# Prologue reordered, both layers written out, router products in column groups, one semaphore per gather

**Trace summary.** How to read it: one execution, slowest core, us unless ns; L and a number is a source line. 1 busy time by engine, 2 the same in 40 slices (tenths; PEclk the granted TensorE clock), 3 DMA queues, 4 the chain that set the end, 5 groups by cost and what they waited for, 6 DMA issues and landing times.

```text
span 1480.6 us, 15563 instructions
## 1 busy us (share of the span) xinstructions
PE 1370.9 (93%) x4961; PEld 762.0 (51%) x4962; DVE 694.4 (47%) x1611; ACT 483.5 (33%) x1283; POOL 87.8 (6%) x123
## 2 busy tenths in 40 slices
PE   5999999998999979999799999999899997999992
PEld 2544544665546654444345445466655566544440
DVE  3263698986624341112033539988673344211112
ACT  4434623554224301111153346255532432111110
POOL 1100000000000021000020000000000001101002
PEclk9999999998999989999999999999899998999996
DMA  9681310004113147999762120100211133599965
GB/s 321 261 349 57 114 57 1 1 1 171 44 71 114 54 180 280 342 380 371 260 232 92 57 106 9 57 1 1 106 66 58 57 114 139 200 392 343 343 255 198
DMA packets 92345, 231.49 MB, mean 156 GB/s; under 512 B 8368, under 2 KB 10992, under 8 KB 92272
## 3 DMA queue, kind: packets, MB, share of 16 engines
q1 hardware_dynamic: 70688, 159.18, 29.8%
q0 software_dynamic: 17728, 65.06, 11.2%
q10 hardware_dynamic: 3856, 6.35, 1.3%
HBM read 186.52 MB, written 44.04 MB: 156 GB/s over the span
## 4 chain that ended last, share of the span: by engine, by line
PE 88%; DVE 5%; issue 3%; ACT 2%; DMA 1%; POOL 0%; DVEq 0%; POOLq 0%; SPq 0%; ACTq 0%
PE bank L623 61%; PE bank L767 6%; PE bank L630 4%; PE bank L787 3%; PE bank L734 3%; PE bank L893 3%; PE bank L656 2%; PE bank L1014 2%; PE bank L823 1%; PE bank L731 1%; PE bank L903 1%; DVE AR L1828 1%; PE bank L813 0%; PE bank L1045 0%; ACT JUNK L1131 0%
## 5 line engine op out<-in xcount | busy, mean ns | idle before, releaser
L623 PE MATMUL bank<-ring,HT 128*128 128x512 f32 (+1 forms) x1088 | 460.5, 578 | 10.8 <-DVE QT L2131 3.9
L623 PEld LDWEIGHTS bank<-ring,HT 128*128 128x128 f32 x1088 | 202.8, 190 | 235.2 <-issue 217.1
L623 PE MATMUL bank<-ring,XC 128*128 128x512 f32 x256 | 119.8, 608 | 0.9 <-issue 0.9
L2122 DVE TENSOR_TENSOR QT<-KT,bank 128x256 f32<-128x256 f32 x32 | 13.5, 421 | 226.5 <-ACT KT L1435 226.5
L623 PE MATMUL bank<-AR,QT 128*128 128x512 f32 x256 | 115.6, 594 | 1.6 <-DVE QT L2131 1.0
L767 PE MATMUL bank<-HT,ring 128*128 128x512 f32 x192 | 91.8, 601 | 0.0
L1435 ACT ACTIVATE KT<-bank 128x256 f32<-128x256 f32 x32 | 12.3, 383 | 225.2 <-PE bank L623 225.2
L1443 ACT ACTIVATE HT<-bank 128x512 f32<-128x512 f32 x64 | 38.2, 597 | 105.7 <-PE bank L623 105.7
L623 PEld LDWEIGHTS bank<-AR,QT 128*128 128x128 f32 x256 | 46.2, 191 | 49.6 <-issue 48.1
L623 PEld LDWEIGHTS bank<-ring,XC 128*128 128x128 f32 x256 | 46.9, 195 | 45.3 <-issue 45.3
L1944 DVE TENSOR_TENSOR X<-X,bank 128x512 f32<-128x512 f32 x32 | 22.0, 687 | 85.9 <-PE bank L623 85.9
(11 more groups left out here) (286 smaller groups left out, 2012.5 us busy)
## 6 DMA issues: line engine op xcount, KB each, us to landing
ring<-in_w_gu SPq DMA_DIRECT2D x32, 2048.0 KB, 12.1
AR<-in_w_dn SPq DMA_DIRECT2D x32, 1024.0 KB, 15.0
ring<-in_w_in SPq DMA_DIRECT2D x12, 2048.0 KB, 8.4
expert_outputs<-HT POOLq DMA_DIRECT2D x32, 512.0 KB, 6.5
XC<-expert_tokens POOLq DMA_DIRECT2D x28, 512.0 KB, 7.5
expert_tokens<-SC POOLq DMA_DIRECT2D x6, 2048.0 KB, 23.5
ring<-in_w_out SPq DMA_DIRECT2D x4, 2048.0 KB, 8.1
ring<-in_x_wk SPq DMA_DIRECT2D x2, 2048.0 KB, 10.8
```

What stands on the lines that cost most here:

```text
L623: last = nc.tensor.matmul(bank, a, b, start=n == 0, stop=n == len(pairs) - 1)
```

**Old kernel.**

| What | us |
|---|---|
| median of 3 runs | 1480.29 (1479.15 to 1481.89) |
| the profiled execution | 1482.13, span 1480.6 |
| TensorE (PE) busy | 1370.9 (93%) |
| VectorE (DVE) busy | 694.4 (47%) |
| ScalarE (ACT) busy | 483.5 (33%) |
| share of PE in the chain that ended last | 88% |
| last gather, from its issue at 1468.00 to its landing | 5.75 |

**Task.**

```python
for l in range(DEPTH):                       # DEPTH = 2, 512 tokens, width 1024, 256 memory rows
    h = rms_norm(x, norm_mix[l])
    u = h @ w_in[l]
    ...                                      # recurrence and sparse attention, rotary angles from positions
    x = x + jnp.concatenate([o_a, o_b], axis=-1) @ w_out[l]
    h = rms_norm(x, norm_x[l])
    m = rms_norm(mem, norm_mem[l])
    x = x + memory_cross_attention(h, m, ...)
    h = rms_norm(x, norm_ffn[l])
    x = x + hierarchical_moe(h, ...)

def hierarchical_moe(h, w_rg, b_rg, w_re, b_re, w_gu, w_dn):
    g_logits = (t @ w_rg).astype(f32) + b_rg.astype(f32)         # 4 groups
    e_all = jnp.einsum('nd,dge->nge', t, w_re).astype(f32) + b_re.astype(f32)   # 4 experts in each
    ...                                      # best group, its two best experts, SwiGLU, weighted sum
```

**Patch.** The norm vectors are loaded by four DMAs each on the queues of SyncE and ScalarE, not by eight of GpSimd's, which takes over three small loads. TensorE turns the memory before the norm vectors, VectorE copies them out before its rotary work, and ScalarE makes the scaled memory copies of layer 0 before it issues the load of the tokens and computes the exponentials and sines. The loop over the layers becomes Python's. The router's products have the weights stationary, 32 columns at a time, in four column groups of the array, and a product with a sum of identity blocks adds the four parts and turns them. Each gather has a semaphore of its own.

```diff
-    out += pair("pxT", 3) + halves("xx", 2) + [("px", 3)] + halves("hfT", 1) + halves("xx", 3)
-    return out + halves("hfT", 2) + halves("hfT", 3) + [("rt",), ("rank",)]
+    out += pair("pxT", 3) + halves("xx", 2) + [("px", 3)] + halves("hfT", 1) + [("xx", 3, 0)] + halves("hfT", 2)
+    out += [("xx", 3, 1), ("rp", 0), ("rp", 1), ("rp", 2)] + halves("hfT", 3) + [("rp", 3)]
+    return out + [("rt",), ("rank",)]
...
-        gathered = [sem1(f"gathered{t}") for t in range(T)]
+        gathered = [[sem1(f"gathered{t}{n}") for n in range(ACTIVE)] for t in range(T)]
...
+        def gain_loads(engine, l):
+
+            for g in range(4):
+                at = (l * 4 + g) * K
+                engine.dma_start(GAIN_ROWS[at:at + K, :].rearrange("k (j n) -> k j n", n=K),
+                                 gain_v[l, :, :, g * K:(g + 1) * K]).then_inc(gains_in, 16)
...
-            sp.dma_start(pos, positions).then_inc(consts_in, 16)
-            sp.dma_start(ROT[:, 0:DH // 2 + IDX_DIM // 2 + 2 * N_EXPERTS], freqs.partition_broadcast(P)).then_inc(consts_in, 16)
-            sp.dma_start(lb_all, lb_raw).then_inc(consts_in, 16)
+            sp.wait_ge(gains_clear, 1)
+            gain_loads(sp, 0)
...
-            pe.wait_ge(gains_in, DEPTH * 4 * 16)
-            nc.tensor.transpose(banks[BANKS - 1][:, 0:P], GAIN_ROWS, idn).then_inc(gains_turned, 1)
             pe.wait_ge(table_in, 16)
-            with pe.Fori(0, DEPTH) as L:
+            for L in range(DEPTH):
                 state = {"n": 0}
-                extra_before = pe.value_load(table[0:1, bass.ds(L + TAB_BEFORE, 1)], min_val=0, max_val=DEPTH * MAX_EXTRA)
+                extra_before = 0 if L == 0 else pe.value_load(table[0:1, bass.ds(L + TAB_BEFORE, 1)], min_val=0, max_val=DEPTH * MAX_EXTRA)
...
+                if L == 0:
+                    pe.wait_ge(gains_in, DEPTH * 4 * 16)
+                    nc.tensor.transpose(banks[BANKS - 1][:, 0:P], GAIN_ROWS, idn).then_inc(gains_turned, 1)
...
                 def router(t):
+
                     emptied(pe, sem, "hfT", t, 1)
-                    return group(banks[at % BANKS][:, t * N_ROUTE:(t + 1) * N_ROUTE],
-                                 [(HT[:, k, t * P:(t + 1) * P], wr_sb[:, k, :]) for k in range(K)])
+                    bank = open_bank("rp", t)
+                    for n in range(2):
+                        for j in range(4):
+                            k = 4 * n + j
+                            last = nc.tensor.matmul(bank[32 * j:32 * j + 32, 0:P],
+                                                    router_sb[:, k * N_ROUTE:k * N_ROUTE + 32],
+                                                    HT[:, k, t * P:(t + 1) * P], start=n == 0, stop=n == 1)
+                    close(last)
...
+                bank = open_bank("rt")
+                for t in range(T):
+                    emptied(pe, sem, "rp", t)
+                    last = nc.tensor.matmul(bank[:, t * N_ROUTE:(t + 1) * N_ROUTE], PARTS_T[:, t, :], sum4,
+                                            start=True, stop=True)
+                close(last)
...
+            act.wait_ge(gains_clear, 1)
+            for l in range(1, DEPTH):
+                gain_loads(act, l)
...
-            act.dma_start(X, x.rearrange("b (t p) d -> p (b t) d", p=P)).then_inc(x_loaded, 16)
...
+            def angles():
+
+                act.dma_start(X, x.rearrange("b (t p) d -> p (b t) d", p=P)).then_inc(x_loaded, 16)
+                act.wait_ge(ropes, 1)
+                own0.done(nc.scalar.activation(lb_all, lb_all, ACT.Exp))
+                act.wait_ge(ropes, 2)
+                own0.done(nc.scalar.activation(KIN[:, :, 0:96], KIN[:, :, 0:96], ACT.Sin))
+                own0.done(nc.scalar.activation(HT[:, 0:T, 0:96], HT[:, 0:T, 0:96], ACT.Sin))
+                act.preload_act_table_set("natural_log_exp_and_others")
...
+                if L == 0:
+                    angles()
...
                 def second(t):
+                    dve.wait_ge(gathered[t][1], L * 16 + 16)
                     dve.wait_ge(first_added, L * T + t + 1)
...
                 for t in range(T):
-                    dve.wait_ge(gathered[t], L * (ACTIVE * 16) + ACTIVE * 16)
+                    dve.wait_ge(gathered[t][0], L * 16 + 16)
```

More of the change, by code:

```diff
@@ L204 @@
 PRODUCTS = products()
-ON_VECTOR = ("hT", "hxT", "hfT", "f", "q", "lv", "dS", "lg", "pv", "xa", "xo", "pxT", "xx", "rt", "rank")
+ON_VECTOR = ("hT", "hxT", "hfT", "f", "q", "lv", "dS", "lg", "pv", "xa", "xo", "pxT", "xx", "rp", "rt", "rank")
 def emptied_by(name):
@@ L478, in hybrid_block @@
         KI = SC[:, 0, 0:T * N_KI].rearrange("p (t n) -> p t n", t=T)
-        wr_sb = sb("wr_sb", [K, N_ROUTE])
+        router_sb = sb("wr_sb", [K * N_ROUTE + 32 - N_ROUTE])
+        wr_sb = router_sb[:, 0:K * N_ROUTE].rearrange("p (k n) -> p k n", k=K)
+        sum4 = JUNK[:, 192:192 + N_ROUTE]
+        PARTS_T = ROT.rearrange("p (t i) -> p t i", t=T)
         banks = [ctx.enter_context(nc.psum_tensor(f"bank{n}", [P, 512], F32))[:, :] for n in range(BANKS)]
         block = ctx.enter_context(nc.Block())
+        gain_v = colparams.rearrange("l (k j) n -> l k j n", k=K)
+        def gain_loads(engine, l):
[3 more added lines that the diff above has]
+                                 gain_v[l, :, :, g * K:(g + 1) * K]).then_inc(gains_in, 16)
         @block.sync
@@ L506, in _ @@
             sp.wait_ge(table_in, 16)
-            with sp.Fori(0, DEPTH) as L:
-                extra_before = sp.value_load(table[0:1, bass.ds(L + TAB_BEFORE, 1)], min_val=0, max_val=DEPTH * MAX_EXTRA)
+            for L in range(DEPTH):
+                extra_before = 0 if L == 0 else sp.value_load(table[0:1, bass.ds(L + TAB_BEFORE, 1)], min_val=0, max_val=DEPTH * MAX_EXTRA)
                 def sources(name):
@@ L931, in router @@
                     emptied(pe, sem, "hfT", t, 1)
-                    return group(banks[at % BANKS][:, t * N_ROUTE:(t + 1) * N_ROUTE],
-                                 [(HT[:, k, t * P:(t + 1) * P], wr_sb[:, k, :]) for k in range(K)])
+                    bank = open_bank("rp", t)
[6 more added lines that the diff above has]
+                    close(last)
                 def ffn_transposes(t):
-                    emptied(pe, sem, "xx", t, 1)
-                    row_transposes("hfT", t, X)
+                    for n in range(2):
+                        emptied(pe, sem, "xx", t, n)
+                        transposes(("hfT", t, n), [X[:, t, (4 * n + k) * P:(4 * n + k + 1) * P] for k in range(4)])
                 queries_x(0)
@@ L966, in _ @@
                 project_x(2 * T - 2)
+                ffn_transposes(2)
                 project_x(2 * T - 1)
-                at = PRODUCTS.index(("rt",))
-                emptied(pe, sem, *PRODUCTS[at - BANKS])
                 router(0)
@@ L973, in _ @@
                 pe.sem_inc(w_used, 1)
-                ffn_transposes(2)
+                router(2)
                 ffn_transposes(3)
-                router(2)
-                open_bank("rt")
-                close(router(3))
+                router(3)
+                bank = open_bank("rt")
[4 more added lines that the diff above has]
+                close(last)
                 pe.wait_ge(sem["chosen"], 1)
@@ L1111, in _ @@
             act.dma_start(masks_in, masks).then_inc(masks_loaded, 16)
-            act.dma_start(X, x.rearrange("b (t p) d -> p (b t) d", p=P)).then_inc(x_loaded, 16)
             own0.need()
[L1114 to L1119, removed]
+            def angles():
[6 more added lines that the diff above has]
+                act.preload_act_table_set("natural_log_exp_and_others")
             act.wait_ge(table_in, 16)
-            with act.Fori(0, DEPTH) as L:
-                extra_before = act.value_load(table[0:1, bass.ds(L + TAB_BEFORE, 1)], min_val=0, max_val=DEPTH * MAX_EXTRA)
+            for L in range(DEPTH):
+                extra_before = 0 if L == 0 else act.value_load(table[0:1, bass.ds(L + TAB_BEFORE, 1)], min_val=0, max_val=DEPTH * MAX_EXTRA)
                 own = Own(act, sem["act_own"])
@@ L1125, in _ @@
                 act.wait_ge(consts_in, 3 * 16)
-                act.preload_act_table_set("natural_log_exp_and_others")
+                if L:
+                    act.preload_act_table_set("natural_log_exp_and_others")
                 def squares(src, scale, dst, junk):
@@ L1184, in _ @@
                 for t in range(T):
+                    if L == 0 and t == 0:
+                        act.wait_ge(x_loaded, 16)
                     act.wait_ge(combined, L * T + t + 1)
@@ L1466, in _ @@
             pool.wait_ge(gains_clear, 1)
[L1467 to L1472, removed]
+            pool.dma_start(pos, positions).then_inc(consts_in, 16)
+            pool.dma_start(ROT[:, 0:DH // 2 + IDX_DIM // 2 + 2 * N_EXPERTS], freqs.partition_broadcast(P))\
+                .then_inc(consts_in, 16)
+            pool.dma_start(lb_all, lb_raw).then_inc(consts_in, 16)
```

(35 more changed lines are left out.)

**Predicted.** TensorE, busy 93% of the span and carrying 88% of the chain of waits, was taken as the bound. From 1480.3 us, minus 6, 4, 0.5, 0.5 and 2.3 gave about 1467 us, range 1461 to 1474 us.

**Effect.** Change in run time: -1.4%.

The changed kernel takes 1458.45 us (1457.75 to 1458.99) against 1479.72 us, a ratio of 0.9858 with an interval of 0.9844 to 0.9872. In a second session it took 1458.95 us against 1480.46 (0.9859, 0.9839 to 0.9880). The two profiled executions lie 24.4 us apart: 1480.6 and 1456.2 us of span.

What follows compares the result with a forecast made beforehand.

Steps and rivals of the forecast that it cites:

- The start: First key product of the memory, at 21.64 us before: would begin at 14 to 17 us, limited by its weights; minus 6 us.
- The seam of the layers: TensorE's 8.89 us wait ahead of layer 1: about half, semaphore hand-over, stays; jump back and code refetch go; minus 4 us.
- register sums: Layer 0: fewer of them give perhaps 0.5 us.
- The router: Last tiles' router products, 3.75 us for two before: one tile in four column groups instead; minus 0.5 us in all.
- The price without overlap: Router's last tile, column groups running one after another: a loss of 2.5 us a layer.
- The price with overlap: Router's last tile, column groups overlapping: a gain of about 1 us a layer.
- The end: Behind the last gather: one VectorE add instead of three of 1.2 to 1.28 us; minus 2.3 us.

**Why the prediction had the direction right and the size too small.**

**The cause.** The kernel got 21.3 us faster because TensorE, which carries 88% of the chain, lost waits and work in three places. In the traces before and after, the start is 5.3 us shorter, the router stretches of both layers together 6.3 us, and the way from the first expert product to layer 1's first key product, with the wait where the layers meet, 7.7 us: 19.3 us in all. With the old start put back alone the kernel took 4.9 us more by its ratio, with the old router 6.4 us more (in the traces of both, layer 0 also ran 2.4 and 2.7 us longer at half clock), and the kernel before with nothing but its layers written out took 10.1 us less, of which the trace puts 7.7 there. The fourth part, a semaphore for each gather, is worth too little to be told by the times. The rest, as far as the traces show it, lies in stretches behind the recurrence that ran at half clock in the one and not in the other.

**The start: right.** The forecast was that the first key product would start at 14 to 17 us and not at 21.64, limited by the landing of its weights, for 6 us. It started at 16.78, released by exactly those weights. The size, 6 us, was 1 us too high: the product came at the late end of its range, 4.9 us earlier than before, and at the turns of the keys the changed kernel is ahead by 5.3 us of its predecessor and by 4.9 of itself with the old start. With the 32-byte pieces ahead of them the weights were issued at 5.96 us, where three traces with the old start have 4.13 to 5.41, and they landed at 16.8 us, where those have 17.4 to 18.8: the pieces did not hold them up. One reading of the rows was short: between the norm vectors and the first scaled copy ScalarE made three table loads (at 15.33, 17.58 and 19.10 us), not two.

**The seam of the layers: mis-sized.** The prediction split the 8.89 us for which TensorE stood idle ahead of layer 1 in halves, the clearing of semaphores which stays and the jump back which goes, and took 4 us, with 0.5 us more for register sums. Half was a guess. With the layers written out alone TensorE stood 2.61 us there, so the loop's way back was 6.3 us. With 0.9 us less on the turns behind it (2.79 us and not 3.67; the granted clock was 0.50 from 742 to 746 us before and 0.73 from 723 to 727 us after) and 0.5 us in the experts of layer 0 the stretch lost 7.7 us. The trace before held a sign of the fetch: the instruction queues carried one packet each within that wait, and none once the layers were written out.

**The router: the step that failed.** The router's products were put into four groups of 32 array columns. The prediction let overlap and no overlap of these groups stand side by side, at 1 us gained and 2.5 us lost a layer, and took 0.5 us gained for both layers. The measured gain is 3.2 us a layer. The price without overlap was nearly right: with all products in one column group the stretch took 35.14 us against 33.09 before, a loss of 2.05. The price with overlap was not: it was counted for the last tile alone. The three tiles ahead of it stand on TensorE's chain as well, 1.52 us where one column group takes 5.43, and the last tile takes 0.64 us and not 1.94. With the old router put back alone the stretches took 6.7 us more than in the changed kernel, and the kernel 6.4 us more by its ratio.

**The end: wrong in size, its cause open.** The prediction removed two adds of 1.2 us from behind the last gather and gave the 2.3 us to the end. In the changed kernel's first trace the adds did move, but the last gather landed 8.19 us after its issue and not 5.75, and from the first gather to the end it took 21.78 us, where the kernel before took 21.89. In its second trace the gather landed in 6.1 us and the end took 20.72. With one semaphore for both gathers put back, the gather landed in 5.9 us, three adds followed it, and the end took 21.90 us. Over five traces with separate semaphores the mean is 21.49 us, over three with shared ones 21.86: 0.4 us gained and not 2.3. The failed assumption is that the landing stays where it was; it came 0.3 to 2.4 us later in all five. Why is not shown. The 4 MB of gathers and 2 MB of stores use the same DMA engines, and earlier adds bring the first store 1.2 to 2.3 us closer to the first gather, but the trace with the quickest landing of the five (6.1 us) had its first store earlier (10.67 us) than the one with the slowest (8.2 and 11.28), and no run held the stores back. The first gather also came later behind the last expert product's start, 9.99 us and not 9.08, so that the kernel's whole end is 0.8 us longer in the first trace.

**The clock: not foreseen.** Behind the recurrence TensorE idles 2.85 us and then turns blocks. In the profiled execution before, the granted clock stayed at 0.50 there for 8.9 us in layer 0 and the stretch was as long in layer 1; in the changed kernel's two traces it was not, and that is 5.4 of the 24.4 us between the first two traces. Kernels with all but one part of the change show the long stretch in one layer or in both. It goes with the moment at which the clock falls in that wait: 0.73 us or more before TensorE starts again in all eight long passes, 0.65 us or less in all eight short ones. Part of the 21.3 us of the medians is this, and how much is open: the kernel before ran between 1476.38 and 1481.89 us, a spread of 5.5 us, which is what two long stretches cost, and the changed one between 1457.75 and 1458.99.

The sum was thus 8 us short: 3 at the seam and 6 at the router, less 1 at the start and 2 at the end; about 2 us are left over, which is an estimate of the clock's share.

**What to carry to other kernels.**

An idle time with no releaser at the top of a long hardware loop can be the loop itself: look for instruction packets in the wait, and where the loop has two passes write it out in a run of its own, rather than guess its share. Products with few output columns are worth turning so that the narrow operand is stationary in column groups, if their count is large enough to pay for the copies and the sum: here the overlap gave 5.2 us a layer and the rest took 2. Where DMA traffic fills the last stretch, the landing can move when compute is taken off it (0.3 to 2.4 us later here), so price such a step from the first transfer to the end and not from the last, and over more than one trace: with the same code it was 21.78 us in one and 20.72 in the next. A part that is worth a few us is read from the stretches of the traces, once those that changed by the clock alone are set apart.

**What the runs showed of the hardware beyond the forecast.**

- The way back of a two-pass layer loop cost TensorE 6.3 us (8.89 us idle with the loop, 2.61 us with the layers written out), with one packet on each of two instruction queues in it.
- Eight products of 128x32 weights by 128x128 floats, shown as 16 records of 273 ns, took 0.64 us in four column groups and 1.94 us in one.
- Eight loads of 4 KB in 32-byte pieces had landed by 10.03 us from two hardware queues, against 12.38 to 13.04 us from GpSimd's in three traces.
- GpSimd's issue of a gather took 0.94 to 1.00 us while VectorE stood still, and 1.17 to 1.84 us in some that overlapped an add of VectorE.
- The same 16 turns and the products behind them took 2.3 to 2.7 us more where the granted clock stayed longer at 0.50, with the same idle time of 2.85 us ahead of them. That was so in eight passes of sixteen, those in which the clock had fallen 0.73 us or more before TensorE started again.
